# The residual add behind two norms moves from VectorE to GpSimd

### What is the reference?

```python
def rmsnorm(x, g):
    return x * rsqrt(mean(x * x, axis=-1) + EPS) * g

# x: (8, 2048, 1024) float32
h = rmsnorm(x, g_mix_pre)
y = concat(rmsnorm(fox(h)), rmsnorm(chunked(h)))      # two groups of attention heads
x = x + rmsnorm(y @ w_out, g_mix_post)                # the site "mix"
h = rmsnorm(x, g_mem_pre)
y = cross_attention(h, mem)                           # before its output projection
x = x + rmsnorm(y @ w_mo, g_mem_post)                 # the site "mem"
h = rmsnorm(x, g_ff_pre)
x = x + rmsnorm(square(relu(h @ w_ff1)) @ w_ff2, g_ff_post)
```

### Which lines change?

`op` on VectorE now only adds the two sums of squares. `ob` on VectorE multiplies the projection, out of PSUM, by root and weight row in one pass per half and writes it to SBUF, and the bank comes free with that. GpSimd adds the product to the residual, in its own place in the list of units: the weight loads whose buffers come free earlier in the list are started before it. The next norm waits for GpSimd's semaphore `po_po`. The feed-forward norm (`fo`) keeps its residual on VectorE and only has one more wait.

```diff
             signal("ac_ps", u[1:])
             signal("dv_pg", u[1:])
             sits(u, ("dv_pg", u[1:]))
-            holds("op", 4, u, ("dv_po", u[1:4]))
+            holds("op", 4, u, ("po_po", u[1:4]))
             slab(("out" if u[2] == "mix" else "mo", u[1], u[4]), ("pe_op", u[1:]))
             if u[4] == 1:
                 signal("dv_pa", u[1:4])
         elif k == "ob":
             signal("ac_pr", u[1:])
-            signal("dv_po", u[1:])
+            signal("po_po", u[1:])
...
-    loads = [x[2:] for x in sorted(loads)]
+    loads.sort()
...
-                act.wait_ge(s["dv_po"], n["dv_po", (I, "mix" if site == "mem" else "mem", t)])
+                act.wait_ge(s["po_po"], n["po_po", (I, "mix" if site == "mem" else "mem", t)])
...
         def op(u):
             _, I, site, t, h = u
+            if h == 1:
+                dve.wait_ge(s["ac_ps"], n["ac_ps", u[1:]])
+                eng.tensor_tensor(out=post_col(site, t, 2), in0=post_col(site, t, 0), in1=post_col(site, t, 1),
+                                  op=ALU.add).then_inc(s["dv_pa"], 1)
+
+        def ob(u):
+            _, I, site, t = u
             row, loaded, cnt = gain_row(I, site)
             dve.wait_ge(loaded, cnt)
-            take_tmp(dve, u)
-            tmp = op_tmp(u)
-            dve.wait_ge(s["ac_ps"], n["ac_ps", u[1:]])
-            eng.tensor_tensor(out=tmp, in0=bank_of(u)[:, :], in1=row[:, h * 512:(h + 1) * 512], op=ALU.mult).then_inc(s["dv_pg"], 1)
-            if h == 1:
-                eng.tensor_tensor(out=post_col(site, t, 2), in0=post_col(site, t, 0), in1=post_col(site, t, 1),
-                                  op=ALU.add).then_inc(s["dv_pa"], 1)
-
-        def ob(u):
-            _, I, site, t = u
-            if site == "mix":
-                dve.wait_ge(d[f"xr{t}"], 16 * (I + 1))
-            dve.wait_ge(s["dv_pg"], n["dv_pg", u[1:] + (1,)])
             dve.wait_ge(s["ac_pr"], n["ac_pr", u[1:]])
-            inst = None
             for h in range(2):
-                xs = xr(I, t)[:, h * 512:(h + 1) * 512]
-                inst = eng.scalar_tensor_tensor(out=xs, in0=op_tmp(("op", I, site, t, h)), scalar=post_col(site, t, 4), in1=xs,
-                                                op0=ALU.mult, op1=ALU.add)
-            inst.then_inc(s["dv_po"], 1)
+                half = ("op", I, site, t, h)
+                take_tmp(dve, half)
+                eng.scalar_tensor_tensor(out=op_tmp(half), in0=bank_of(half)[:, :], scalar=post_col(site, t, 4),
+                                         in1=row[:, h * 512:(h + 1) * 512], op0=ALU.mult, op1=ALU.mult).then_inc(s["dv_pg"], 1)
...
+            dve.wait_ge(s["po_po"], n["po_po", (I, "mem", t)])
...
-        for key, end in T["loads"]:
+
+        def load(key, end):
             if end is not None:
                 pool.wait_ge(s[end[0]], n[end])
             if key[0] == "cq":
                 eng.dma_start(out=wcq[:], in_=w_in_v[:, :, 1544 + key[2] * 128:1544 + key[2] * 128 + 128]).then_inc(d["wcq"], 16)
             else:
-                eng.dma_start(out=slab_buf(key), in_=slab_src(key)).then_inc(slab_sem(key)[0], 16)
+                eng.dma_start(out=slab_buf(key)[:], in_=slab_src(key)).then_inc(slab_sem(key)[0], 16)
+
+        def ob(u):
+            _, I, site, t = u
+            if site == "mix":
+                pool.wait_ge(d[f"xr{t}"], 16 * (I + 1))
+                if I == 0:
+                    pool.wait_ge(s["dv_xn"], n["dv_xn", ("kv", 0, 1)])
+            inst = None
+            for h in range(2):
+                pool.wait_ge(s["dv_pg"], n["dv_pg", u[1:] + (h,)])
+                xs = xr(I, t)[:, h * 512:(h + 1) * 512]
+                inst = eng.tensor_tensor(out=xs, in0=op_tmp(("op", I, site, t, h)), in1=xs, op=ALU.add)
+            inst.then_inc(s["po_po"], 1)
+
+
+        ready = list(T["loads"])
+        for here, u in enumerate(SEQ):
+            while ready and ready[0][0] < here:
+                load(*ready.pop(0)[2:])
+            if u[0] == "ob":
+                ob(u)
```

More of the change, by code:

```diff
@@ L1118, in op @@
             _, I, site, t, h = u
-            row, loaded, cnt = gain_row(I, site)
-            dve.wait_ge(loaded, cnt)
-            take_tmp(dve, u)
-            tmp = op_tmp(u)
-            dve.wait_ge(s["ac_ps"], n["ac_ps", u[1:]])
-            eng.tensor_tensor(out=tmp, in0=bank_of(u)[:, :], in1=row[:, h * 512:(h + 1) * 512], op=ALU.mult).then_inc(s["dv_pg"], 1)
             if h == 1:
+                dve.wait_ge(s["ac_ps"], n["ac_ps", u[1:]])
                 eng.tensor_tensor(out=post_col(site, t, 2), in0=post_col(site, t, 0), in1=post_col(site, t, 1),
@@ L1130, in ob @@
             _, I, site, t = u
-            if site == "mix":
-                dve.wait_ge(d[f"xr{t}"], 16 * (I + 1))
-            dve.wait_ge(s["dv_pg"], n["dv_pg", u[1:] + (1,)])
+            row, loaded, cnt = gain_row(I, site)
+            dve.wait_ge(loaded, cnt)
             dve.wait_ge(s["ac_pr"], n["ac_pr", u[1:]])
-            inst = None
             for h in range(2):
-                xs = xr(I, t)[:, h * 512:(h + 1) * 512]
-                inst = eng.scalar_tensor_tensor(out=xs, in0=op_tmp(("op", I, site, t, h)), scalar=post_col(site, t, 4), in1=xs,
-                                                op0=ALU.mult, op1=ALU.add)
-            inst.then_inc(s["dv_po"], 1)
+                half = ("op", I, site, t, h)
+                take_tmp(dve, half)
+                eng.scalar_tensor_tensor(out=op_tmp(half), in0=bank_of(half)[:, :], scalar=post_col(site, t, 4),
+                                         in1=row[:, h * 512:(h + 1) * 512], op0=ALU.mult, op1=ALU.mult).then_inc(s["dv_pg"], 1)
         def mp(u):
```

### What did one profiled run look like?

How to read it: one execution, slowest core, us unless ns; L and a number is a source line. 1 busy time by engine, 2 the same in 40 slices (tenths; PEclk the granted TensorE clock), 3 DMA queues, 4 the chain that set the end, 5 groups by cost and what they waited for, 6 DMA issues and landing times.

```text
span 1282.8 us, 18729 instructions; the slowest of 8 cores (1260.4 to 1282.8 us)
## 1 busy us (share of the span) xinstructions
PE 1108.6 (86%) x5445; PEld 521.6 (41%) x5552; DVE 581.3 (45%) x1155; ACT 653.7 (51%) x1418; POOL 111.3 (9%) x131
## 2 busy tenths in 40 slices
PE   2967768989999988989999998889877779999996
PEld 1433424444444443434444443434333324444442
DVE  4365526475642335465553253536235326265302
ACT  2356625666654335576774446577666524343301
POOL 1001000001101100100111100100000011111100
PEclk9978889999999988999999989999999889999998
DMA  9966695739768995829867897844554489969991
GB/s 186 162 139 90 140 132 93 105 58 172 102 103 123 136 232 84 136 32 167 123 94 113 130 184 129 125 73 69 89 131 66 66 122 147 176 91 191 160 150 66
DMA packets 146897, 156.75 MB, mean 122 GB/s; under 512 B 22768, under 2 KB 138736, under 8 KB 146672
## 3 DMA queue, kind: packets, MB, share of 16 engines
q0 software_dynamic: 131184, 121.82, 66.4%
q1 hardware_dynamic: 15616, 33.72, 8.7%
HBM read 268.96 MB, written 8.39 MB: 216 GB/s over the span
## 4 chain that ended last, share of the span: by engine, by line
PE 63%; ACT 11%; DMA 9%; issue 9%; DVE 8%; ACTq 0%; POOL 0%; DVEq 0%; POOLq 0%
PE bank L605 61%; DMA wsl<-w_out 4%; DMA wsl<-w_in 3%; ACT pt L870 2%; DMA qz<-w_out 1%; ACT arena L815 1%; PE bank L615 1%; ACT rd L878 1%; ACT rd L877 1%; ACT rd L880 1%; DVE pt L1094 1%; DVE y L1106 1%; DMA wsl<-w_mv 1%; ACT junk L901 1%; DVE arena L998 1%
## 5 line engine op out<-in xcount | busy, mean ns | idle before, releaser
L605 PE MATMUL bank<-actT,wsl 128*128 128x512 bf16 (+1 forms) x1593 | 382.3, 387 | 11.6 <-DVE qz L1036 3.9
L605 PEld LDWEIGHTS bank<-actT,wsl 128*128 128x128 bf16 x1632 | 161.3, 101 | 194.2 <-issue 31.3
L870 ACT ACTIVATE pt<-bank,biasI 128x512 bf16<-128x512 f32 (+3 forms) x288 | 166.3, 629 | 69.1 <-PE bank L605 64.0
L605 PE MATMUL bank<-wsl,actT 128*128 128x512 bf16 x683 | 174.4, 401 | 25.0 <-DMA wsl<-w_out 14.4
L605 PE MATMUL bank<-wsl,arena 128*128 128x512 bf16 x753 | 177.6, 385 | 1.1 <-issue 0.2
L1154 DVE TENSOR_TENSOR arena<-f32p 128x512 bf16<-128x512 f32 x128 | 87.9, 690 | 134.8 <-ACT f32p L934 134.6
L934 ACT ACTIVATE f32p<-bank 128x512 f32<-128x512 f32 x128 | 76.0, 597 | 104.2 <-PE bank L605 99.6
L870 ACT ACTIVATE pt<-bank,cch 128x512 bf16<-128x512 f32 (+1 forms) x192 | 90.3, 522 | 73.1 <-PE bank L605 69.8
L605 PEld LDWEIGHTS bank<-wsl,actT 128*128 128x128 bf16 x704 | 70.8, 103 | 112.5 <-issue 45.2
L605 PEld LDWEIGHTS bank<-wsl,arena 128*128 128x128 bf16 x768 | 75.3, 99 | 86.2 <-issue 4.7
L605 PE MATMUL bank<-pt,fv 128*128 128x512 bf16 (+3 forms) x280 | 79.8, 353 | 18.9 <-ACT pt L870 8.8
(11 more groups left out here) (146 smaller groups left out, 1184.8 us busy)
## 6 DMA issues: line engine op xcount, KB each, us to landing
wsl<-w_ff POOLq DMA_DIRECT2D x52, 1024.0 KB, 10.1
wsl<-w_in POOLq DMA_DIRECT2D x21, 1024.0 KB, 10.6
arena<-x SPq DMA_DIRECT2D x16, 512.0 KB, 8.0
wsl<-w_mq POOLq DMA_DIRECT2D x8, 1024.0 KB, 14.6
wsl<-w_out POOLq DMA_DIRECT2D x7, 1024.0 KB, 16.3
xres<-x SPq DMA_DIRECT2D x12, 512.0 KB, 12.0
wsl<-w_mo POOLq DMA_DIRECT2D x6, 1024.0 KB, 9.2
out<-xres SPq DMA_DIRECT2D x12, 512.0 KB, 7.9
```

What stands on the lines that cost most here:

```text
L605: inst = eng.matmul(out, lhsT=l, rhs=r, start=(first and i == 0), stop=(last and i == len(pairs) - 1))
L870: eng.activation(out=pt_of(u)[:, n0:n1], in_=bank_of(u)[:, n0:n1], func=AF.Exp, bias=bias, scale=1.0).then_inc(s["ac_ex"], 1)
```

### What were the times without the change?

| | before |
|---|---|
| time, three runs | 1286.83, 1330.38, 1430.37 us |
| time of the profiled execution | 1284.35 us |
| span of its slowest core | 1282.8 us |
| TensorE matmul, busy | 1108.6 us (86%) |
| ScalarE, busy | 653.7 us (51%) |
| VectorE, busy | 581.3 us (45%) |
| GpSimd, busy (starting transfers) | 111.3 us (9%) |
| chain that ended last, TensorE | 63% |
| chain, ScalarE, VectorE, transfers, issue | 11%, 8%, 9%, 9% |

### What happened to the run time?

Change in run time: +3.6%.

The changed kernel took 1336.69 us (median of 4, 1334.04 to 1377.13); against the kernel before the ratio is 1.0358, with a 95% interval of 1.0296 to 1.0421. It is slower. Some executions of both kernels ran disturbed, with the cores of one die at a lower granted clock (here the one of 1377.13 us), and the ratio is taken over the others. The profiled execution took 1334.04 us, where the one of before took 1284.35 us.

A forecast was written before the change was run, and what follows sets the result against it. TensorE, busy for 86% of the span, was taken to hide the change where its queue is full, leaving the norms' loops exposed. 16 loops of 1.0 us plus 2 us on 1284.35 us were written as 1303 us, range 1278 to 1336.

The forecast's parts named there:

- In such a loop the multiplication taken away brings the root forward by 0.61 us.: In each token tile's loop at the norms: without the multiplication before the sum of squares, the root comes 0.61 us sooner.
- I take 1.0 us a loop: Behind the root at the norms: estimated loss per exposed loop from GpSimd's adds, between bounds of 0.14 and 1.6 us.
- the upper bound: Loss of 1.6 us per norm loop, if GpSimd adds at half VectorE's rate, two adds of 1.5 us.
- 16 exposed loops.: At the norms: ScalarE waited for the residual at 16 of the first 24 tiles, so 16 us in all.
- Banks held until the root, weight loads behind adds: 2 us more.: PSUM banks held until the root and weight loads queued on GpSimd behind adds: 2 us more, by estimate.
- TensorE's queue hides the longer loops and VectorE, free earlier, ends waits in the attention.: Rival for norm loops and the attention between them: about 1275 us; no chance of its own given.
- the 48 us named: VectorE's residual passes: 48 us that the change takes away, claimed not to come off the time.
- The price of GpSimd's add.: GpSimd's residual add at the norms: by the skill's 1.96 times VectorE's time, the loop would lose near 1.6 us.

### Why was the prediction wrong?

At the two norms of a block each tile goes through a loop: sum of squares, root, residual, the next norm's statistics. The main cause of the loss stands there: two adds on GpSimd, 1.265 us each and one after the other, lie between the root of a tile and the next statistics, and the norms' sites run at the pace of that loop. With the adds left out, and the banks held as in the change, the kernel took 1285.15 us beside 1282.03 us of the kernel before (ratio 1.0022); the weight loads then no longer queue behind adds either, and what that is worth stands in the fourth point.

The prediction named this cause and sized it as 16 loops of 1.0 us, plus 2 us: 18 us on 1284.35 us (it wrote 1303, the sum is 1302), with a range of 1278 to 1336, and a time within 2% as the likeliest outcome. The change was slower by 3.6% (1.0296 to 1.0421) and its profiled spans were 49.7 us longer; the median of 1336.69 us lies just above the range. The mechanism was right, and both factors of the 16 us were too small.

- **"In such a loop the multiplication taken away brings the root forward by 0.61 us."** Half right. In loops without attention work between square and root on ScalarE the way from the square to VectorE's pass shrank from 2.23 to 1.64 us. Where two exponentials of the attention follow the square on ScalarE, the root waited for them, and the way was 2.40 us after 2.33 us. There the sum of squares came sooner, but ScalarE was not yet free to use it.
- **"I take 1.0 us a loop", between 0.14 and 1.6 us.** This term was mis-sized. VectorE's first pass behind the root to the next statistics went from 1.57 to 3.53 us, so 1.96 us are lost, less 0.59 us at best. Over the 24 loops between the tiles of a site the mean loss is 1.63 us. That this is the upper bound is partly luck: the bound took adds of 1.5 us, where 1.265 us were measured, and a gain of 0.61 us in every loop, which many did not have.
- **"16 exposed loops."** This is the step that failed most. The count was of the tiles in which ScalarE waited for the residual before the change. In the others it had other work to do, but the slack was less than the delay: after the change it waited at 30 of 32 tiles, 81.4 us instead of 18.5 us. Of the 24 loops between tiles 23 got longer (one, at the second site of block 1, got 1.63 us shorter and the next 4.08 us longer), by 39.2 us together, where 16 us were forecast. The other 10.5 us of the 49.7 us lie outside them. The way from VectorE's first pass at a site to its first statistics is the same way once more (14.3 us before and 28.7 us after, summed over the eight sites), and TensorE's busy time rose by 15.0 us in the mean of the cores, at a granted clock of 0.956 instead of 0.964; which of these makes up the rest was not measured alone.
- **"Banks held until the root, weight loads behind adds: 2 us more."** The banks cost little, though the list of waits seems to contradict it: TensorE waited 31.3 us for such banks after the change. Yet with banks held in the same way and no add the time was that of before, and with the multiplication put back in front of the root, so that banks come free early, and the adds kept on GpSimd, it was 1332.25 us, 1.0369 times that of before, as slow as the change. The loads are a smaller matter than the adds, but not nothing by themselves: with the loads alone held up, in the kernel before, the time was 1299.83 us, 1.2% more. In the change TensorE's waits for transfers stayed near where they were (24.9 us in the mean of the cores, 23.1 us before).
- **"TensorE's queue hides the longer loops and VectorE, free earlier, ends waits in the attention."** This rival, 1275 us, did not happen. TensorE's waits for the attention tiles that VectorE masks (line 1094) were 32.8 us before and 34.3 us after: VectorE's saved work was not what they waited for. At the first site of block 1 TensorE had 17.8 us of work in 20.9 us, too little to fill the 27.2 us of after. VectorE's relief was also 32 us and not the 48 us named: it still makes two passes per tile behind the root, and what left it is the multiplication in front.
- **The price of GpSimd's add.** The Trainium skill (GPSIMD Engine Reference, Elementwise — side-by-side cycle accounting) has an fp32 add on GpSimd at 1.96 times VectorE's time, for 2048 elements; by it the prediction put the loss near its upper bound. The trace nearly agrees: 1.265 us for 512 elements, against 0.691 us of VectorE's two-input multiplication of the same size, 1.83 times. No run here has 2048 elements.

As a dose: with one of the two adds put back on VectorE the loops sum to 169.6 us, between 143.7 us before and 182.9 us in the change, and the time was 1311.2 us, 1.0217 of before, between 1 and 1.0358.

### What carries over to other kernels?

Before work moves to an engine that is idle for 90% of the span, find the loop in which it would stand, and add up its latency there: the mean load of an engine says nothing of it. Count as exposed each pass of a loop whose slack is below the delay, not only those that already wait. An earlier result is worth something only if the engine that takes it is free then: look at what stands in that engine's queue between.

### What was not expected of the hardware?

An add on VectorE with both inputs in SBUF took longer beside GpSimd's add. The groups of VectorE in the kernel with one add on each engine (busy us, mean ns):

```profile
L1154 DVE TENSOR_TENSOR arena<-f32p 128x512 bf16<-128x512 f32 x128 | 88.0, 691 | 137.8 <-ACT f32p L936 137.7
...
L1140 DVE TENSOR_TENSOR xres<-arena,xres 128x512 f32<-128x512 f32 x24 | 28.8, 1201 | 2.5
```

Line 1154 squares a tile (one f32 tile as both inputs) and takes 691 ns, with no add on GpSimd beside it. The nearest pass to the add of line 1140 is the residual pass of the kernel before, with two f32 inputs and an f32 output of the same size in SBUF: 746 ns. The add takes 1201 ns. It begins 0.62 us after GpSimd's and ends 0.55 us after GpSimd's has ended, and GpSimd's took 1.267 us, where it took 1.265 us in the change. So it is at all 32 tiles: VectorE's add ends 0.55 to 0.56 us behind GpSimd's, even where it began after 0.49 us and took 1.348 us. The same add without GpSimd's beside it was not run, so the cause is read from this pattern. In the change, too, VectorE's masking of attention tiles (line 1094, two inputs in SBUF) took 0.915 to 1.305 us in five of its 128x128 instructions, all beside GpSimd's adds; before the change none of this size took more than 0.227 us. VectorE's passes with one input in PSUM and one in SBUF took 0.743 us beside GpSimd's adds, and 0.745 us in the kernel without adds. The Trainium skill (SBUF — State Buffer, Who interferes with whom) states that a VectorE instruction with two SBUF inputs contends with a GpSimd instruction that reads SBUF; these rows agree.
